# Second expert layer: weights and activations loaded two chunks to a transfer

## The chip, the cores and the metric

One of the eight cores of a Trainium2 chip runs the whole program. The metric is the time of the device in microseconds. TensorE multiplies, ScalarE (ACT), VectorE (DVE) and GpSimd (POOL) prepare its operands, and SyncE (SP) issues nearly all transfers between HBM and SBUF.

## What is computed

A sequence of 512 tokens of width 1024 goes through two transformer blocks. The last part of the second block is a layer of experts: each token picks 8 x 16 of 16,384 experts. The reference, cut to that part:

```python
def peer_ffn(u, w_q, sub_keys, u_tab, v_tab):
    ...                                     # picks: expert (T, H, K), gates g (T, H, K)
    def chunk(args):
        xc, ec, gc = args
        act = jax.nn.gelu(jnp.einsum('cd,chkd->chk', xc, u_tab[ec]), approximate=False)
        return jnp.einsum('chk,chkd->cd', gc * act, v_tab[ec])
```

For 384 of the 512 tokens the kernel doesn't gather experts but computes all of them: h = gelu(x u^T) for every expert, times a gate that is zero where the expert wasn't picked, times the table v. The 16,384 experts are cut into 128 chunks of 128. The other 128 tokens gather their rows one pick at a time.

## The kernel before

The first expert layer (h = gelu of x times u) runs over 128 chunks and stores each chunk's h, 128 experts x 384 tokens, in HBM (`h_scratch`). The gates of all chunks stand in HBM too (`g_scratch`). The second expert layer, which the change touches, again runs over 128 chunks c:

- SyncE loads the chunk's activations into `h_raw` (`load_h`, lines 1986 to 1990) and its rows of the table into `v_raw` (`load_v`, lines 1982 to 1984). Both have four buffers, taken in turn (c % 4). Every eight chunks it loads the gates of eight chunks into `g_in` (`load_g`, lines 1992 to 1999), behind the loads of an eighth chunk.
- VectorE multiplies `h_raw` by its gates in place (`weighted`, line 2569). ACT rounds `h_raw` to the type that TensorE multiplies quickly, `h_hi` (line 2110), and VectorE takes the difference, `h_lo` (`weighted_low`, line 2573). The same is done for the weights: ACT makes `v_hi` (line 2101), POOL the difference `v_lo` (line 2105).
- TensorE multiplies low by high, high by low and high by high parts, 18 products of 512 columns a chunk (line 2372), and sums over all chunks in PSUM.
- Beside it POOL gathers rows of v for the other 128 tokens (line 2088), and VectorE adds them up (line 2585), about one a chunk.

Each engine runs its instructions in the order written, and semaphores tie the engines together. A load into a buffer of chunk c waits until the low part of chunk c - 4 is made (semaphores `v_lo` and `h_lo`, which begin at 4). `v_hi` waits for its load and for the products of chunk c - 4 (`out_done`). VectorE's order in the loop at lines 2590 to 2597 is `weighted(c + 1)`, then `weighted_low(c)`, then the picks.

SyncE's order is `peer_loads` (lines 2001 to 2030). The loads of chunks 0 to 3 stand in the loop of the first layer, one chunk a step, after step 120 (`FETCH_AT`), behind the load of u for four steps ahead (line 1965) and the store of h (line 1970). The other chunks follow in `fetch` (lines 2032 to 2037), four at a time, each time h, then v.

Of the kernel before, what the change touches and what calls it, by code (L numbers as in the profile page):

```python
# [8 lines left out]
F32 = mybir.dt.float32  # L9
# [3 lines left out]
ALU = mybir.AluOpType  # L13
ACT = mybir.ActivationFunctionType
AX_X = mybir.AxisListType.X

P = 128
# [3 lines left out]
NT = S - GT  # L21
D = 1024
# [97 lines left out]
def build_program(nc, io):  # L120
    with ExitStack() as ctx:
        sems = {}

        def sem(name):
            if name not in sems:
                sems[name] = ctx.enter_context(nc.semaphore(name))
            return sems[name]

        def at(name, shape, offset, dt=F32):
            return nc.alloc_sbuf_tensor_at(name, list(shape), dt, offset=offset)  # L130
# [90 lines left out]
        def wait(eng, *needs):  # L221
            for name, value in needs:
                if value > 0:
                    eng.wait_ge(sem(name), value)
# [4 lines left out]
        def load_blocks(sp, first, last):  # L229
            for g in range(first, last):  # L230

                sp.wait_ge(sem("lo_done"), g + 1)
                n = size_of(g)
                sp.dma_start(raw[g % 2][:, :n], io["w_small"][g, :, :n]).then_inc(sem(f"raw_loaded{g % 2}"), 16)
# [810 lines left out]
        def scr(kb):  # L1045
            return SCR + int(kb * KB)
# [783 lines left out]
        TG = 64  # L1830
# [4 lines left out]
        h_dram = nc.dram_tensor("h_scratch", (NK, P, NT), F32).ap()  # L1835
# [72 lines left out]
        h_act = [at(f"h_act{i}", [P, NT], WH + (8 + 2 * i) * KB) for i in range(2)]  # L1908
        u_bank = att_bank[2:4]

        v_raw = [at(f"v_raw{i}", [P, D], scr(32 + 4 * i)) for i in range(4)]
        v_hi = [at(f"v_hi{i}", [P, D], scr(48 + 4 * i), F32R) for i in range(4)]
        v_lo = [at(f"v_lo{i}", [P, D], scr(64 + 4 * i), F32R) for i in range(4)]
        g_in = [at(f"g_in{i}", [P, NG, OCT, TG], o) for i, o in enumerate((scr(80), scr(20)))]
        h_raw = [at(f"h_raw{i}", [P, NT], scr(92 + 1.5 * i)) for i in range(4)]
        h_hi = [at(f"h_hi{i}", [P, NT], scr(1.5 * i), F32R) for i in range(4)]
        h_lo = [at(f"h_lo{i}", [P, NT], scr(6 + 1.5 * i), F32R) for i in range(4)]
        gain_row = at("gain_row", [P, D], WH)
# [18 lines left out]
        FETCH_AT = PRE + MID + 8  # L1937
# [22 lines left out]
        def load_u(sp, c):  # L1960

            if c >= NK:
                return
            sp.wait_ge(sem("u_lo"), c + 1)
            sp.dma_start(u_raw[c % 4][:, :, :], io["expert_u"][c]).then_inc(sem(f"x_in_u_loaded{c % 4}"), 16)

        def store_h(sp, c):

            sp.wait_ge(sem("ge"), c + 3)
            sp.dma_start(h_dram[c], h_act[c % 2][:, :]).then_inc(sem(f"h_stored{c % 2}"), 16)  # L1970

        def store_g(sp, j, piece):

            sp.wait_ge(sem("g_free"), 3 + 4 * GB * (j + 1))
            octs = NK // OCT // GPIECES
            part = stage[j % 2][:, piece * octs * OCT:(piece + 1) * octs * OCT, :]
            sp.dma_start(g_dram[j, piece * octs:(piece + 1) * octs, 0:P].rearrange("n p c t -> p n c t"),
                         part.rearrange("p (n c) t -> p n c t", c=OCT)).then_inc(sem(f"g_out{j % 2}"), 16)
# [1 line left out]
        assert PRE % 4 == 0 and POST >= 8 and MID_STEP % 2 == 0 and NBATCH % MID_BATCHES == 0  # L1980

        def load_v(sp, c):
            sp.wait_ge(sem("v_lo"), c + 1)
            sp.dma_start(v_raw[c % 4][:, :], io["expert_v"][c]).then_inc(sem(f"v_loaded{c % 4}"), 16)

        def load_h(sp, c):

            sp.wait_ge(sem("h_lo"), c + 1)
            sp.wait_ge(sem(f"h_stored{c % 2}"), 32 + 16 * (c // 2))
            sp.dma_start(h_raw[c % 4][:, :], h_dram[c]).then_inc(sem(f"h_loaded{c % 4}"), 16)  # L1990

        def load_g(sp, o):

            if o == 1:
                sp.wait_ge(sem("dot_done"), P)
            if o >= 2:
                sp.wait_ge(sem("h_f"), 4 + OCT * (o - 1))
            sp.dma_start(g_in[o % 2][:, :, :, :], g_dram[:, o, 0:P].rearrange("g p c t -> p g c t"))\
              .then_inc(sem(f"g_loaded{o % 2}"), 16)

        def peer_loads(sp):

            sp.wait_ge(sem("ca_lo"), CA_H)
            sp.dma_start(subkeys[:, :], io["subkeys_t"].rearrange("p h n -> p (h n)")).then_inc(sem("single_loads"), 16)
            load_blocks(sp, LAYER["peer_q"]["block"] + 2, NB)

            sp.wait_ge(sem("lo_done"), NB + 1)
            load_u(sp, 0)
            load_u(sp, 1)
            sp.wait_ge(sem("lo_done"), NB + 2)  # L2010
            load_u(sp, 2)
            load_u(sp, 3)
            for c in range(NK):
                load_u(sp, c + 4)
                store_h(sp, c)
                j, step = divmod(c - PRE, MID // NG)
                if 1 <= j <= NG and step % 2 == 0 and step < 2 * GPIECES:
                    store_g(sp, j - 1, step // 2)
                if c == FETCH_AT:
                    wait(sp, ("g_out0", 16 * GPIECES * NG // 2), ("g_out1", 16 * GPIECES * NG // 2))  # L2020
                    load_g(sp, 0)
                if FETCH_AT < c <= FETCH_AT + 4:
                    load_h(sp, c - FETCH_AT - 1)
                    load_v(sp, c - FETCH_AT - 1)

            for i in range(1, QUADS):
                fetch(sp, i)
                if i == 2:
                    sp.wait_ge(sem("u_used"), 2 + NK)
                    sp.dma_start(gain_row[:, :], io["norm_final_rows"]).then_inc(sem("single_loads"), 16)  # L2030

        def fetch(sp, i):
            for n in range(4):
                load_h(sp, 4 * i + n)
                load_v(sp, 4 * i + n)
            if i % 2 and i + 1 < QUADS:
                load_g(sp, (i + 1) // 2)
# [58 lines left out]

        def split_v_hi(act, c):

            act.wait_ge(sem(f"v_loaded{c % 4}"), 16 * (c // 4 + 1))
            act.wait_ge(sem("out_done"), c + 1)  # L2100
            act.activation(v_hi[c % 4][:, :], v_raw[c % 4][:, :], ACT.Copy).then_inc(sem("v_hi"), 1)  # L2101

        def split_v_lo(pool, c):
            pool.wait_ge(sem("v_hi"), c + 1)
            pool.tensor_tensor(v_lo[c % 4][:, :], v_raw[c % 4][:, :], v_hi[c % 4][:, :].bitcast(F32), ALU.subtract)\  # L2105
                .then_inc(sem("v_lo"), 1)

        def split_h_hi(act, c):
            act.wait_ge(sem("h_f"), c + 5)
            act.activation(h_hi[c % 4][:, :], h_raw[c % 4][:, :], ACT.Copy).then_inc(sem("h_hi"), 1)  # L2110

        def block3_pool(pool):
            for b in range(LAYER["peer_q"]["block"] + 2, LAYER["peer_q"]["block"] + 4):
# [17 lines left out]
        def block3_act(act):  # L2131
# [92 lines left out]
            for c in range(PRE + MID, NK):  # L2224
                chunk(c)
                if c >= NK - 4:
                    split_v_hi(act, c - (NK - 4))
                    split_h_hi(act, c - (NK - 4))

            for c in range(4, NK):  # L2230
                split_v_hi(act, c)
                split_h_hi(act, c)
                if c == 5:
                    act.wait_ge(sem("dot_done"), P)
                    act.activation(dots[:, :], dots[:, :], ACT.Gelu).then_inc(sem("dot_done"), 1)
# [154 lines left out]
        def block3_dve(dve, chain):  # L2390
# [23 lines left out]
            for n in range(HC):  # L2414
# [5 lines left out]
                if n % 2:  # L2420

                    h = n // 2
# [138 lines left out]
            def weighted(c):  # L2561

                if c >= NK:
                    return
                dve.wait_ge(sem(f"h_loaded{c % 4}"), 16 * (c // 4 + 1))
                if c % OCT == 0:
                    dve.wait_ge(sem(f"g_loaded{c // OCT % 2}"), 16 * (c // (2 * OCT) + 1))
                h = h_raw[c % 4][:, :].rearrange("p (g t) -> p g t", t=TG)
                dve.tensor_tensor(h, h, g_in[c // OCT % 2][:, :, c % OCT, :], ALU.mult).then_inc(sem("h_f"), 1)  # L2569

            def weighted_low(c):
                dve.wait_ge(sem("h_hi"), c + 1)
                dve.tensor_tensor(h_lo[c % 4][:, :], h_raw[c % 4][:, :], h_hi[c % 4][:, :].bitcast(F32), ALU.subtract)\  # L2573
                   .then_inc(sem("h_lo"), 1)

            def picked(j):
# [10 lines left out]
                ins.then_inc(sem("vg_used"), 1)  # L2587

            weighted(0)
            for c in range(NK):  # L2590
                weighted(c + 1)
# [35 lines left out]
        @block.sync  # L2627
        def _(sp):
            sp.dma_start(params[:, :], io["params"]).then_inc(sem("single_loads"), 16)
            load_slices(sp)  # L2630
            block12_loads(sp, LAYER["peer_q"]["block"] + 2)
            peer_loads(sp)
            store_output(sp)
# [131 lines left out]
```

## Time and profile before

| | |
|---|---|
| time, median of 3 runs | 2447.86 us (2445.9 to 2449.64) |
| the profiled execution | 2447.47 us, its span 2445.7 us |
| busy: PE, POOL, DVE, ACT | 97%, 56%, 74%, 46% of the span |
| second expert layer on PE | first product at 1914.4 us, last one begun at 2436.9 us |
| granted TensorE clock | 0.992 of full speed over the span |
| HBM traffic | 194 GB/s over the span |

The page of the profile gives the busy time of each engine over the whole span; the rows that the prediction uses come from it and from narrower views of the same trace: stretches of time, single lines or tiles of the kernel, and the timeline, in which an instruction's idle time before it and what ended that stand in brackets.

### The profile page before, as it was taken

To read this page: it belongs to the slowest core of one execution; us is meant where nothing else is said; L and a number is where in the kernel's file an instruction comes from. 1 tells how busy PE (TensorE), PEld (TensorE's weight loads), DVE (VectorE), ACT (ScalarE), POOL (GpSimd) and SP (SyncE) were. 2 spreads that over 40 slices of the span, in tenths; PEclk is the share of its full clock that TensorE was granted. 3 is DMA by queue.
4 is the path that set the end of the run, shared out by engine and by line. 5 is a ranking of instruction groups with operands and counts; after the bars stand their busy time and mean duration, and the time that the engine had idled before them with its cause. 6 is when DMAs were issued, how large, how long until landed. Compare 5 with 4: busy or idle time off the path is not lost.

```text
span 2445.7 us, 32871 instructions
## 1 busy us (share of the span) xinstructions
PE 2373.1 (97%) x11991; PEld 2003.6 (82%) x11991; DVE 1801.7 (74%) x3041; ACT 1116.7 (46%) x2159; POOL 1374.8 (56%) x701
## 2 busy tenths in 40 slices
PE   8999999999999999999999989999999999999998
PEld 7766888888886666887889989999999888888887
DVE  5976685153226767564899958999994699999998
ACT  4246322222214555335534337888882333333333
POOL 4422455455432211434435756777777789889885
PEclk9999999999999999999999989999999999999999
DMA  4200222322521111222225657999999899999995
GB/s 158 86 18 18 95 94 83 107 103 75 185 88 52 36 36 53 103 104 104 87 75 164 200 191 254 344 351 356 355 352 379 328 370 378 370 356 366 360 359 206
DMA packets 152501, 476.61 MB, mean 195 GB/s; under 512 B 14768, under 2 KB 47920, under 8 KB 142000
## 3 DMA queue, kind: packets, MB, share of 16 engines
q1 hardware_dynamic: 115504, 340.69, 38.6%
q0 software_dynamic: 36864, 134.23, 15.1%
q8 instruction: 72, 1.18, 0.2%
q14 instruction: 61, 0.50, 0.1%
HBM read 422.44 MB, written 52.43 MB: 194 GB/s over the span
## 4 chain that ended last, share of the span: by engine, by line
PE 53%; DVE 26%; issue 9%; DMA 7%; POOL 2%; ACT 2%; SPq 0%; DVEq 0%; ACTq 0%; POOLq 0%
PE bank_pair L285 13%; PE bank_pair L287 13%; PE bank_pair L286 13%; DVE bank_pair L2585 4%; DMA h_raw<-h_scratch 4%; DVE h_lo L2573 3%; DVE cacc L540 2%; PE bank_pair L2341 2%; PE bank_pair L1426 1%; DVE stage L2520 1%; DVE one_hot L2469 1%; DMA v_raw<-expert_v 1%; PE bank_pair L1463 1%; PE bank_pair L762 1%; POOL w_lo L254 1%
## 5 line engine op out<-in xcount | busy, mean ns | idle before, releaser
L254 POOL TENSOR_TENSOR w_lo<-w_raw,w_hi 128x2048 fp32r<-128x2048 f32 (+3 forms) x94 | 411.0, 4373 | 577.4 <-ACT w_hi L249 577.4
L2049 POOL TENSOR_TENSOR u_lo<-u_raw,u_hi 128x1024 fp32r<-128x1024 f32 x128 | 315.1, 2462 | 183.1 <-ACT u_hi L2045 182.6
L285 PE MATMUL bank_pair<-uh,u_lo 128*128 128x384 f32 x1024 | 348.5, 340 | 11.7 <-POOL u_lo L2049 9.2
L286 PE MATMUL bank_pair<-ul,u_hi 128*128 128x384 f32 x1024 | 345.6, 338 | 0.0
L287 PE MATMUL bank_pair<-uh,u_hi 128*128 128x384 f32 x1024 | 345.5, 337 | 0.0
L2105 POOL TENSOR_TENSOR v_lo<-v_raw,v_hi 128x1024 fp32r<-128x1024 f32 x128 | 310.2, 2424 | 44.4 <-ACT v_hi L2101 43.0
L249 ACT ACTIVATE w_hi<-w_raw 128x2048 fp32r<-128x2048 f32 (+3 forms) x95 | 171.5, 1805 | 291.2 <-PE bank_pair L287 283.1
L2569 DVE TENSOR_TENSOR h_raw<-h_raw,g_in 128x384 f32<-128x384 f32 x128 | 257.1, 2009 | 36.9 <-DMA h_raw<-h_scratch 36.9
L2101 ACT ACTIVATE v_hi<-v_raw 128x1024 fp32r<-128x1024 f32 x128 | 135.8, 1061 | 270.5 <-PE bank_pair L2372 198.0
L285 PE MATMUL bank_pair<-xh,w_lo 128*128 128x512 f32 x624 | 245.3, 393 | 4.5 <-DVE sig L1715 2.0
L287 PE MATMUL bank_pair<-xh,w_hi 128*128 128x512 f32 x624 | 242.9, 389 | 0.0
L286 PE MATMUL bank_pair<-xl,w_hi 128*128 128x512 f32 x624 | 242.9, 389 | 0.0
L2372 PE MATMUL bank_pair<-v_lo,h_hi 128*128 128x512 f32 x768 | 236.6, 389 | 0.0
L2372 PE MATMUL bank_pair<-v_hi,h_hi 128*128 128x512 f32 x768 | 236.5, 389 | 0.0
L2372 PE MATMUL bank_pair<-v_hi,h_lo 128*128 128x512 f32 x768 | 236.4, 389 | 0.0
L2045 ACT ACTIVATE u_hi<-u_raw 128x1024 fp32r<-128x1024 f32 x128 | 135.4, 1058 | 213.2 <-PE bank_pair L287 189.2
L285 PEld LDWEIGHTS bank_pair<-uh,u_lo 128*128 128x128 f32 x1024 | 194.7, 190 | 16.0 <-POOL u_lo L2049 12.8
L286 PEld LDWEIGHTS bank_pair<-ul,u_hi 128*128 128x128 f32 x1024 | 194.9, 190 | 0.0
L287 PEld LDWEIGHTS bank_pair<-uh,u_hi 128*128 128x128 f32 x1024 | 194.5, 190 | 0.0
L2528 DVE CUSTOM_DVE_ANT_0 ug<-bank_pair,ug 128x1024 f32<-128x1024 f32 x128 | 151.3, 1219 | 35.5 <-DMA ug<-expert_u_rows,idx_u 35.5
L2372 PEld LDWEIGHTS bank_pair<-v_lo,h_hi 128*128 128x128 f32 x768 | 143.9, 188 | 30.5 <-issue 0.8
L2372 PEld LDWEIGHTS bank_pair<-v_hi,h_hi 128*128 128x128 f32 x768 | 144.2, 188 | 30.0
(457 smaller groups left out, 5309.3 us busy)
## 6 DMA issues: line engine op xcount, KB each, us to landing
w_raw<-w_small SPq DMA_DIRECT2D x77, 1024.0 KB, 4.8
u_raw<-expert_u SPq DMA_DIRECT2D x128, 512.0 KB, 5.5
v_raw<-expert_v SPq DMA_DIRECT2D x128, 512.0 KB, 7.4
h_scratch<-h_act SPq DMA_DIRECT2D x128, 192.0 KB, 4.1
g_scratch<-stage SPq DMA_DIRECT2D x24, 1024.0 KB, 7.0
g_in<-g_scratch SPq DMA_DIRECT2D x16, 1536.0 KB, 11.7
h_raw<-h_scratch SPq DMA_DIRECT2D x128, 192.0 KB, 6.4
w_raw<-w_small SPq DMA_DIRECT2D x8, 768.0 KB, 4.1
```

What stands on the lines that cost most here:

```text
L249: act.activation(wh[g % 2][:, :n], raw[g % 2][:, :n], ACT.Copy).then_inc(sem("hi_done"), 1)
L254: pool.tensor_tensor(wl[g % 2][:, :n], raw[g % 2][:, :n], wh[g % 2][:, :n].bitcast(F32), ALU.subtract).then_inc(sem("lo_done"), 1)
L285: pe.matmul(out, al, bh, start=(k == 0), stop=False)
L286: pe.matmul(out, ah, bl, start=False, stop=False)
L287: last = pe.matmul(out, ah, bh, start=False, stop=(k == len(pairs) - 1))
L2045: act.activation(u_hi[c % 2][:, :, :], u_raw[c % 4][:, :, :], ACT.Copy).then_inc(sem("u_hi"), 1)
L2049: pool.tensor_tensor(u_lo[c % 2][:, :, :], u_raw[c % 4][:, :, :], u_hi[c % 2][:, :, :].bitcast(F32), ALU.subtract)\
L2101: act.activation(v_hi[c % 4][:, :], v_raw[c % 4][:, :], ACT.Copy).then_inc(sem("v_hi"), 1)
L2105: pool.tensor_tensor(v_lo[c % 4][:, :], v_raw[c % 4][:, :], v_hi[c % 4][:, :].bitcast(F32), ALU.subtract)\
L2372: last = pe.matmul(acc[tt][:, cols], h[s][:, tokens], v[s][:, cols], start=start and n == 0, stop=stop and n == 2)
L2528: dve.tensor_tensor_reduce(out=rows[:, :], in0=x_tok[:, :], in1=rows[:, :], scale=1.0, scalar=0.0, op0=ALU.mult, op1=ALU.add, accum_out=do ...
L2569: dve.tensor_tensor(h, h, g_in[c // OCT % 2][:, :, c % OCT, :], ALU.mult).then_inc(sem("h_f"), 1)
```

## The change

Two buffers of two chunks each take the place of four buffers of one, at the same addresses. One transfer loads two chunks of v, another two chunks of h. A load waits for the low parts of both chunks that lay in its buffers. The first layer's loop issues the pairs at steps 121 and 123. The instructions that compute read halves of the pairs, and wait for the pair's semaphore.

```diff
--- before.py
+++ after.py
@@ -1908,11 +1908,13 @@
         h_act = [at(f"h_act{i}", [P, NT], WH + (8 + 2 * i) * KB) for i in range(2)]
         u_bank = att_bank[2:4]
 
-        v_raw = [at(f"v_raw{i}", [P, D], scr(32 + 4 * i)) for i in range(4)]
+        v_pair = [at(f"v_pair{i}", [P, 2, D], scr(32 + 8 * i)) for i in range(2)]
+        v_raw = [v_pair[i // 2][:, i % 2, :] for i in range(4)]
         v_hi = [at(f"v_hi{i}", [P, D], scr(48 + 4 * i), F32R) for i in range(4)]
         v_lo = [at(f"v_lo{i}", [P, D], scr(64 + 4 * i), F32R) for i in range(4)]
         g_in = [at(f"g_in{i}", [P, NG, OCT, TG], o) for i, o in enumerate((scr(80), scr(20)))]
-        h_raw = [at(f"h_raw{i}", [P, NT], scr(92 + 1.5 * i)) for i in range(4)]
+        h_pair = [at(f"h_pair{i}", [P, 2, NT], scr(92 + 3 * i)) for i in range(2)]
+        h_raw = [h_pair[i // 2][:, i % 2, :] for i in range(4)]
         h_hi = [at(f"h_hi{i}", [P, NT], scr(1.5 * i), F32R) for i in range(4)]
         h_lo = [at(f"h_lo{i}", [P, NT], scr(6 + 1.5 * i), F32R) for i in range(4)]
         gain_row = at("gain_row", [P, D], WH)
@@ -1980,14 +1982,17 @@
         assert PRE % 4 == 0 and POST >= 8 and MID_STEP % 2 == 0 and NBATCH % MID_BATCHES == 0
 
         def load_v(sp, c):
-            sp.wait_ge(sem("v_lo"), c + 1)
-            sp.dma_start(v_raw[c % 4][:, :], io["expert_v"][c]).then_inc(sem(f"v_loaded{c % 4}"), 16)
+            sp.wait_ge(sem("v_lo"), c + 2)
+            sp.dma_start(v_pair[c // 2 % 2][:, :, :], io["expert_v"][c:c + 2].rearrange("c p d -> p c d"))\
+              .then_inc(sem(f"v_loaded{c // 2 % 2}"), 16)
 
         def load_h(sp, c):
 
-            sp.wait_ge(sem("h_lo"), c + 1)
-            sp.wait_ge(sem(f"h_stored{c % 2}"), 32 + 16 * (c // 2))
-            sp.dma_start(h_raw[c % 4][:, :], h_dram[c]).then_inc(sem(f"h_loaded{c % 4}"), 16)
+            sp.wait_ge(sem("h_lo"), c + 2)
+            for i in range(c, c + 2):
+                sp.wait_ge(sem(f"h_stored{i % 2}"), 32 + 16 * (i // 2))
+            sp.dma_start(h_pair[c // 2 % 2][:, :, :], h_dram[c:c + 2].rearrange("c p t -> p c t"))\
+              .then_inc(sem(f"h_loaded{c // 2 % 2}"), 16)
 
         def load_g(sp, o):
 
@@ -2019,7 +2024,7 @@
                 if c == FETCH_AT:
                     wait(sp, ("g_out0", 16 * GPIECES * NG // 2), ("g_out1", 16 * GPIECES * NG // 2))
                     load_g(sp, 0)
-                if FETCH_AT < c <= FETCH_AT + 4:
+                if c in (FETCH_AT + 1, FETCH_AT + 3):
                     load_h(sp, c - FETCH_AT - 1)
                     load_v(sp, c - FETCH_AT - 1)
 
@@ -2030,7 +2035,7 @@
                     sp.dma_start(gain_row[:, :], io["norm_final_rows"]).then_inc(sem("single_loads"), 16)
 
         def fetch(sp, i):
-            for n in range(4):
+            for n in range(0, 4, 2):
                 load_h(sp, 4 * i + n)
                 load_v(sp, 4 * i + n)
             if i % 2 and i + 1 < QUADS:
@@ -2096,18 +2101,18 @@
 
         def split_v_hi(act, c):
 
-            act.wait_ge(sem(f"v_loaded{c % 4}"), 16 * (c // 4 + 1))
+            act.wait_ge(sem(f"v_loaded{c // 2 % 2}"), 16 * (c // 4 + 1))
             act.wait_ge(sem("out_done"), c + 1)
-            act.activation(v_hi[c % 4][:, :], v_raw[c % 4][:, :], ACT.Copy).then_inc(sem("v_hi"), 1)
+            act.activation(v_hi[c % 4][:, :], v_raw[c % 4], ACT.Copy).then_inc(sem("v_hi"), 1)
 
         def split_v_lo(pool, c):
             pool.wait_ge(sem("v_hi"), c + 1)
-            pool.tensor_tensor(v_lo[c % 4][:, :], v_raw[c % 4][:, :], v_hi[c % 4][:, :].bitcast(F32), ALU.subtract)\
+            pool.tensor_tensor(v_lo[c % 4][:, :], v_raw[c % 4], v_hi[c % 4][:, :].bitcast(F32), ALU.subtract)\
                 .then_inc(sem("v_lo"), 1)
 
         def split_h_hi(act, c):
             act.wait_ge(sem("h_f"), c + 5)
-            act.activation(h_hi[c % 4][:, :], h_raw[c % 4][:, :], ACT.Copy).then_inc(sem("h_hi"), 1)
+            act.activation(h_hi[c % 4][:, :], h_raw[c % 4], ACT.Copy).then_inc(sem("h_hi"), 1)
 
         def block3_pool(pool):
             for b in range(LAYER["peer_q"]["block"] + 2, LAYER["peer_q"]["block"] + 4):
@@ -2562,15 +2567,15 @@
 
                 if c >= NK:
                     return
-                dve.wait_ge(sem(f"h_loaded{c % 4}"), 16 * (c // 4 + 1))
+                dve.wait_ge(sem(f"h_loaded{c // 2 % 2}"), 16 * (c // 4 + 1))
                 if c % OCT == 0:
                     dve.wait_ge(sem(f"g_loaded{c // OCT % 2}"), 16 * (c // (2 * OCT) + 1))
-                h = h_raw[c % 4][:, :].rearrange("p (g t) -> p g t", t=TG)
+                h = h_raw[c % 4].rearrange("p (g t) -> p g t", t=TG)
                 dve.tensor_tensor(h, h, g_in[c // OCT % 2][:, :, c % OCT, :], ALU.mult).then_inc(sem("h_f"), 1)
 
             def weighted_low(c):
                 dve.wait_ge(sem("h_hi"), c + 1)
-                dve.tensor_tensor(h_lo[c % 4][:, :], h_raw[c % 4][:, :], h_hi[c % 4][:, :].bitcast(F32), ALU.subtract)\
+                dve.tensor_tensor(h_lo[c % 4][:, :], h_raw[c % 4], h_hi[c % 4][:, :].bitcast(F32), ALU.subtract)\
                    .then_inc(sem("h_lo"), 1)
 
             def picked(j):
```

## Rows read from the trace of the kernel before

**Rows 1.** The page: the span and TensorE's busy time

```profile
span 2445.7 us, 32871 instructions
...
PE 2373.1 (97%) x11991; PEld 2003.6 (82%) x11991; DVE 1801.7 (74%) x3041; ACT 1116.7 (46%) x2159; POOL 1374.8 (56%) x701
```

**Rows 2.** Stretches A:B: PE, PEld, DVE, ACT, POOL busy us, granted clock, DMA share, GB/s

```profile
1880.00:1915.00 35.00, 30.68 (x172) 29.31 (x171) 16.02 (x21) 13.79 (x20) 21.94 (x13) 1.00 0.87 344
1915.00:2437.00 522.00, 521.99 (x2303) 431.62 (x2301) 483.76 (x383) 191.90 (x259) 445.45 (x255) 1.00 0.94 347
2004.20:2035.90 31.70, 31.70 (x141) 26.27 (x140) 29.26 (x25) 12.57 (x16) 28.84 (x17) 1.00 1.01 377
```

**Rows 3.** Line 2372: min/median/max ns, first and last start

```profile
L2372 PE MATMUL bank_pair<-v_lo,h_hi x768: 389/389/468, 1914.4 to 2436.0; 128*128 128x512 f32 x192
...
L2372 PE MATMUL bank_pair<-v_hi,h_hi x768: 387/389/397, 1915.4 to 2436.9; 128*128 128x512 f32 x192
```

**Rows 4.** The page, DMA issues: count, KB each, median us to landing

```profile
v_raw<-expert_v SPq DMA_DIRECT2D x128, 512.0 KB, 7.4
...
g_in<-g_scratch SPq DMA_DIRECT2D x16, 1536.0 KB, 11.7
h_raw<-h_scratch SPq DMA_DIRECT2D x128, 192.0 KB, 6.4
```

**Rows 5.** Costliest groups, 1915 to 2437: busy us, mean ns, idle before

```profile
L2105 POOL TENSOR_TENSOR v_lo<-v_raw,v_hi 128x1024 fp32r<-128x1024 f32 x127 | 307.4, 2421 | 44.4 <-ACT v_hi L2101 43.0
...
L2088 POOL DMA_INDIRECT vg<-expert_v,idx_u x128 | 138.1, 1079 | 22.7 <-issue 12.1 <-PE bank_pair L287 2.2
L2101 ACT ACTIVATE v_hi<-v_raw 128x1024 fp32r<-128x1024 f32 x125 | 132.6, 1061 | 270.5 <-PE bank_pair L2372 198.0 <-DMA v_raw<-expert_v 72.5
```

**Rows 6.** Timeline, chunks 24 to 32: start us, us, instruction [idle before <-releaser]

```profile
2004.22 1.06 ACT L2101 ACTIVATE v_hi<-v_raw 128x1024 fp32r<-128x1024 f32 x1 [4.41 <-DMA v_raw<-expert_v]
...
2007.15 1.07 ACT L2101 ACTIVATE v_hi<-v_raw 128x1024 fp32r<-128x1024 f32 x1 [1.46 <-DMA v_raw<-expert_v]
...
2020.36 0.55 DVE L2573 TENSOR_TENSOR h_lo<-h_raw,h_hi 128x384 fp32r<-128x384 f32 x1
...
2020.93 0.32 SPq L1990 DMA_DIRECT2D h_raw<-h_scratch  x1
...
2021.78 0.43 SPq L1998 DMA_DIRECT2D g_in<-g_scratch  x1
...
2034.74 0.56 DVE L2569 TENSOR_TENSOR h_raw<-h_raw,g_in 128x384 f32<-128x384 f32 x1 [1.58 <-DMA h_raw<-h_scratch]
...
2035.91 1.06 ACT L2101 ACTIVATE v_hi<-v_raw 128x1024 fp32r<-128x1024 f32 x1 [3.86 <-DMA v_raw<-expert_v]
```

**Rows 7.** Timeline: chunks 40 and 48, the starts of the next two octets

```profile
2068.06 1.06 ACT L2101 ACTIVATE v_hi<-v_raw 128x1024 fp32r<-128x1024 f32 x1 [4.54 <-DMA v_raw<-expert_v]
...
2099.04 1.06 ACT L2101 ACTIVATE v_hi<-v_raw 128x1024 fp32r<-128x1024 f32 x1 [2.88 <-DMA v_raw<-expert_v]
```

**Rows 8.** Tile v_raw, 2021.2 to 2021.4 (chunk 31's load): issue to landing

```profile
DMA to landing us min/median/max: 6.3/6.3/6.3
```

**Rows 9.** Tile v_raw, 2115 to 2180 (16 loads): issue to landing

```profile
DMA to landing us min/median/max: 5.0/6.9/11.4
```

**Rows 10.** Timeline: chunks 8 and 9

```profile
1941.10 1.06 ACT L2101 ACTIVATE v_hi<-v_raw 128x1024 fp32r<-128x1024 f32 x1 [7.10 <-DMA v_raw<-expert_v]
...
1942.25 2.40 POOL L2105 TENSOR_TENSOR v_lo<-v_raw,v_hi 128x1024 fp32r<-128x1024 f32 x1 [0.77 <-ACT v_hi L2101]
...
1944.03 1.06 ACT L2101 ACTIVATE v_hi<-v_raw 128x1024 fp32r<-128x1024 f32 x1 [1.45 <-DMA v_raw<-expert_v]
```

**Rows 11.** Timeline: the first layer's chunk 126, its load and who waits

```profile
1888.58 0.43 SPq L1965 DMA_DIRECT2D u_raw<-expert_u  x1
...
1902.21 1.06 ACT L2045 ACTIVATE u_hi<-u_raw 128x1024 fp32r<-128x1024 f32 x1 [4.06 <-DMA u_raw<-expert_u]
...
1906.00 0.44 PE L285 MATMUL bank_pair<-uh,u_lo 128*128 128x384 f32 x1 [2.08 <-POOL u_lo L2049]
```


## The prediction

> **What bounds the kernel now.** I read the page first: of a span of 2445.7 us TensorE is busy for 2373.1 [rows 1], so only some 73 us of the span can be won by feeding it better. The change touches the second expert layer, so next comes the table of stretches. From 1915 to 2437 TensorE is busy 521.99 of 522.00 us at a granted clock of 1.00, the upper of its two levels, 2.4 GHz [rows 2]. Line 2372 gives that stretch its exact ends: first product at 1914.4, last one begun at 2436.9, 389 ns long [rows 3]. That is 522.9 us for 128 chunks, 4.085 us for one and 32.7 us for eight. Eight chunks, which share one load of gates (g), are called an octet here; chunks are counted from 0, and a load of g is issued right behind the weights of the last chunk of an octet.
>
> So no transfer, and no engine but TensorE, sets the time of this stage today. A faster load can give nothing here. What matters is how much spare time the loads have, because a change of loads can only cost it. That is read where the pipeline runs as fast as it can: at chunks 24, 40 and 48 the activation that splits the weights was idle until its transfer landed, at 2004.22, 2068.06 and 2099.04 [rows 6, 7], and chunk 32 did the same at 2035.91 [rows 6]. The three octets between took 31.7, 32.2 and 31.0 us, 31.6 in the mean. The DMA engines were busy all that time (share 1.01, 377 GB/s) [rows 2]. So the chain that feeds TensorE needs 31.6 us of an octet's 32.7: about 1.1 us of spare time, 3%.
>
> One octet of that chain, from rows 6: the weights of chunk 24 land at 2004.22. Four chunks then go through ACT (1.06 us, once) and POOL, whose subtract (2.42) and gather (1.08) follow each other, some 3.7 us a chunk with the gaps [rows 5]. VectorE's last subtract of chunk 27 ends at 2020.36 + 0.55 = 2020.91, and SyncE, which waited for it, issues the load of chunk 31's activations at 2020.93, its weights 0.37 us behind, then g at 2021.78. Chunk 31's weights land 6.3 us after their issue [rows 8]; behind them in the same queue come g, chunk 32's activations (multiplied from 2034.74 on) and its weights, which end the octet at 2035.91.
>
> **What the change removes and adds.** Half of the issues of two loads go away: 64 + 64 of them, each 0.3 to 0.5 us of SyncE [rows 6, 11]. SyncE computes nothing and mostly waits, so that is worth nothing. The bytes stay: 512 KB and 192 KB a chunk, 0.72 MB together, and 1536 KB of g an octet [rows 4]. Compute instructions are the same in number, shape and place.
>
> What it adds is lateness. A pair's load waits until both buffers of the pair two before are given back. For the odd chunk that is the wait of today; for the even chunk it is one chunk, some 3.7 to 4.1 us, later. Queued behind that wait on SyncE are the pair's weights and g; waiting for them are VectorE's multiply (line 2569) and ACT's split (line 2101). VectorE's order makes it worse: the multiply of chunk c + 1 stands ahead of the last subtract of chunk c, so the subtract that frees a pair waits for the landing of the next pair. Only one pair ahead of the one in work can be under way, where three chunks are today. And a pair counts as landed when its second chunk has landed.
>
> **The chain after, term by term.** Its first part, from the landing at the start of an octet to VectorE's subtract of the fourth chunk, stays. Two terms grow.
> - The end of the octet's loads. Chunk 8m + 6 now comes together with 8m + 7, from a queue that has run nearly empty. No row shows such a pair; the nearest is a single load of weights that met little: 5.0 us at least [rows 9], 5.4 with the 0.37 behind the activations. The second chunk's 0.72 MB add between 1.9 us (at 377 GB/s) and 2.9 us (next term): 7.3 to 8.3, against 6.3 + 0.37 = 6.7 today [rows 8]. So +0.6 to +1.6; I take 1.0, near the middle, since nothing tells the two apart.
> - The start of the next octet. Its first split must now wait for chunk 8m + 1 as well. Today that lands 2.93 us after 8m (2007.15 against 2004.22 [rows 6], and 1944.03 against 1941.10 [rows 10]). At the queue's whole rate 0.72 MB take 1.9. I take 2.4, midway: the 2.9 were seen with the DMA engines full, and a longer octet leaves them some air.
>
> The octet becomes 31.6 + 1.0 + 2.4 = 35.0 us, 2.3 over TensorE's 32.7: the chain becomes the bound and TensorE stands still 2.3 us at the first chunk of each octet. From both sides: 31.0 + 0.6 + 1.9 = 33.5 (0.8 over) and 32.2 + 1.6 + 2.9 = 36.7 (4.0 over).
>
> How often: chunks 16, 24, ... 120 are 14 starts of an octet, 14 x 2.3 = 32.2 us (11 to 56). At chunk 8 there is still some lead: its split ends at 1942.25 + 2.40 = 1944.65, TensorE takes it at 1914.4 + 8 x 4.085 = 1947.1, so 2.4 of the 3.4 are covered and 1.0 is lost (0 to 2).
>
> The end of the first layer loses too. There the loads of chunk 1 (0.72 MB) now stand ahead of the first layer's load for its chunk 126, issued at 1888.58; ACT sat idle until that landed at 1902.21, and TensorE 2.08 us behind it [rows 11]. So nothing covers that load: 0.72 MB at that stretch's 344 GB/s [rows 2] are 2.1 us (0 if the order in the queue matters less than I think, 3 at most). The load of chunk 127 stands behind the same bytes as before.
>
> Sum: 32.2 + 1.0 + 2.1 = 35.3 us. The profiled execution took 2447.47 us, 1.8 more than its span and within 0.4 of the median of the runs (2447.86); 2447.5 + 35.3 = 2482.8, so 2483. The ends: 11 + 0 + 0 gives 2458, 56 + 2 + 3 gives 2508.
>
> **Rivals.** Nothing is lost: larger transfers drain faster, and the chain stays under 32.7 us. For it: 64 transfers fewer of each kind wait for their own start and end, and over the stage the weights' split waits for TensorE (198.0 us) more than for its loads (72.5) [rows 5]. Against it: it would have to take 2.3 us off an octet of 35.0 through which the same bytes must pass, and where the DMA engines were saturated they were so with single chunks. Decided by the landing of a pair: if its second chunk adds 0.5 us at either place, the octet is 31.6 + 2 x 0.5 = 32.6 and the time is 2447 to 2452. It can't be much below: TensorE's stage has no idle time. The Trainium skill, "DMA: Bandwidth & Descriptors", section "Measured (HBM→SBUF, 128 partitions, SWDGE, issued from GpSimd)", speaks for this rival and against my forecast: it advises transfers of 1 MiB or more, and tells of a fixed cost of about 2 us for each in the section "Anatomy of one DMA". By that page's cost, as an estimate, two saved transfers on the chain in each of its two places would be worth up to 8 us an octet, and the time would be TensorE's 2447. The trace speaks against it: a share of 1.01 [rows 2] leaves no gaps between transfers in which such a cost could lie.
>
> More is lost: the loop of two pairs binds also where no g is in the way. A pair lands; ACT, two subtracts of POOL with a gather between and VectorE's two operations take 1.06 + 3.7 + 2.4 + 1.0 = 8.2; then the next pair of the same buffers lands 7.3 to 8.3 later: 15.5 to 16.5 against 16.34 for four chunks. If pairs land in 9 to 10 us, as single weights do behind g (up to 11.4 [rows 9]), that adds 1 to 2 us an octet, 14 to 28 in all: 2497 to 2511.
>
> **Chances.** The forecast (chain of the octet, once each octet) 0.66; nothing lost 0.18; more lost 0.16. The predicted time is that of the first. The range of 8 in 10 takes its bounds, 2458 and 2508, and most of the case above: 2456 to 2511. About 0.2%, 4.9 us, is what a measurement of this kernel can tell from no change. Faster by more would need 4.9 us from a stage without idle time: 0.03. Within 0.2%: the first rival's remainder, 0.15. Slower: 0.82.
>
> **What would show it.** Line 2372 then has waits of about 2 us at every eighth chunk where it has none; the stage from its first to its last product grows from 522.9 to some 556 us; ACT's idle time for the weights grows at those chunks, while TensorE's releases no longer end most of its waits; the DMA share of the stage falls below 0.94, since the engines run empty between pairs. The forecast is wrong if line 2372 stays without gaps (first rival), or has them at every fourth chunk (second), or if the time goes where none of these terms stands.

## The result and the profile after

The changed kernel takes 2503.1 us (median of 8 runs, 2493.1 to 2512.6), the kernel before beside it 2447.3 (8 runs, 2443.4 to 2451.6). The ratio is 1.0226, with a 95% interval from 1.0207 to 1.0244: about 55 us lost. The forecast was 2483, so the direction and the range held, and the size of the loss did not: 35 us were foreseen. The profiled execution took 2504.67 us, 57.2 more than that of the kernel before; the terms below are terms of these 57.2.

The page of the kernel after, its span, TensorE's busy time and the three loads (count, KB each, median us from issue to landing):

```profile
span 2502.9 us, 32679 instructions
...
PE 2394.4 (96%) x11991; PEld 2011.2 (80%) x11991; DVE 1791.6 (72%) x3041; ACT 1111.2 (44%) x2159; POOL 1373.2 (55%) x701
...
v_pair<-expert_v SPq DMA_DIRECT2D x64, 1024.0 KB, 7.4
...
g_in<-g_scratch SPq DMA_DIRECT2D x16, 1536.0 KB, 13.5
h_pair<-h_scratch SPq DMA_DIRECT2D x64, 384.0 KB, 5.2
```

A pair of weights lands as soon after its issue as a single chunk did, in 7.4 us [rows 4]. Read alone, that looks like a gain: twice the bytes in the same time. The time is lost before the issue and behind it. And g takes 13.5 us where it took 11.7.

Stretches of the kernel after (A:B, TensorE, its weight loads, VectorE, ACT, POOL busy us, granted clock, DMA share, GB/s): the whole second layer, and its octet from chunk 24 to 32:

```profile
1920.40:2493.30 572.90, 539.19 (x2306) 436.29 (x2304) 471.71 (x383) 186.87 (x259) 444.24 (x255) 0.98 0.86 316
2021.10:2057.40 36.30, 33.55 (x147) 26.76 (x146) 31.36 (x24) 11.52 (x16) 28.77 (x17) 1.00 0.91 332
```

The layer took 522.9 us and now takes 572.8, and its DMA share fell from 0.94 to 0.86 [rows 2]. The octet that was full of transfers (1.01) is at 0.91, and took 36.4 us instead of 31.7. Line 2377 is the product. It stood at line 2372, where TensorE was busy for 521.99 of 522.00 us [rows 2, 3]; now it waits, and the view shows who is late, each with us and times:

```profile
L2377 PE MATMUL bank_pair<-v_lo,h_hi x768: 387/389/766, 1920.4 to 2491.9; 128*128 128x512 f32 x192
...
L2377 PE MATMUL bank_pair<-v_hi,h_hi x768: 387/389/632, 1921.4 to 2492.8; 128*128 128x512 f32 x192
...
  POOL v_lo L2110: 37.6, 16
  DVE h_lo L2578: 33.6, 20
```

The two sums may not be added: a wait of the product and one of its weight load can be the same one. By chunk, of the time over 4.085 us 33.9 us lie just ahead of the first products of the 15 chunks 8, 16, ... 120, 11.8 within those chunks (some 10 of it in six that ran at half clock, see the last section), and little elsewhere (1.6 ahead of the last two). ACT's split of the weights waits for its load alone; of the 198.0 us for TensorE [rows 5] nothing is left:

```profile
ACT v_hi L2106 <- DMA v_pair<-expert_v: 293.9, 62, 9.8
```

One octet in order of time, chunks 24 to 32 (start us, us, instruction, in brackets the idle time before it and what ended it), to be laid beside [rows 6]:

```profile
2021.05 1.06 ACT L2106 ACTIVATE v_hi<-v_pair 128x1024 fp32r<-128x1024 f32 x1 [7.17 <-DMA v_pair<-expert_v]
...
2037.17 0.55 DVE L2578 TENSOR_TENSOR h_lo<-h_pair,h_hi 128x384 fp32r<-128x384 f32 x1
...
2037.74 0.36 SPq L1994 DMA_DIRECT2D h_pair<-h_scratch  x1
...
2038.67 0.47 SPq L2003 DMA_DIRECT2D g_in<-g_scratch  x1
...
2045.93 1.06 ACT L2106 ACTIVATE v_hi<-v_pair 128x1024 fp32r<-128x1024 f32 x1 [4.89 <-DMA v_pair<-expert_v]
...
2053.55 0.56 DVE L2574 TENSOR_TENSOR h_pair<-h_pair,g_in 128x384 f32<-128x384 f32 x1 [1.99 <-DMA h_pair<-h_scratch]
...
2057.43 1.06 ACT L2106 ACTIVATE v_hi<-v_pair 128x1024 fp32r<-128x1024 f32 x1 [6.97 <-DMA v_pair<-expert_v]
...
2061.49 0.70 PE L2377 MATMUL bank_pair<-v_lo,h_hi 128*128 128x512 f32 x2 [2.40 <-DVE h_lo L2578]
```

Chunk 24's pair lands at 2021.05. VectorE gives chunk 27's buffer back at 2037.72, and only then go out the activations and weights of chunks 30 and 31, and g behind them. That pair lands at 2045.93, g at 2052.4 (13.7 us after its issue), chunk 32's activations at 2053.55, its weights with chunk 33's at 2057.43. Then TensorE has waited 2.40 us. This is the forecast's chain, and it is longer than TensorE's 32.7 us at every octet.

### The profile page after: what moved, and what is told of

It is laid out like the page before. It is cut to its first block, busy times and chain, and to the rows that moved or that the text cites. A ratio compares the mean times of both kernels' runs of the same rounds, so it can differ in the third digit from the quotient of the medians.

```text
span 2502.9 us, 32679 instructions
## 1 busy us (share of the span) xinstructions
PE 2394.4 (96%) x11991; PEld 2011.2 (80%) x11991; DVE 1791.6 (72%) x3041; ACT 1111.2 (44%) x2159; POOL 1373.2 (55%) x701
## 4 chain that ended last, share of the span: by engine, by line
PE 52%; DVE 23%; DMA 12%; issue 8%; ACT 2%; POOL 2%; SPq 1%; ACTq 0%; DVEq 0%; POOLq 0%
PE bank_pair L285 13%; PE bank_pair L287 13%; PE bank_pair L286 13%; DMA v_pair<-expert_v 9%; DVE bank_pair L2590 3%; DVE cacc L540 2%; DVE h_lo L2578 2%; DMA h_pair<-h_scratch 2%; PE bank_pair L2346 2%; DMA u_raw<-expert_u 1%; PE bank_pair L1426 1%; PE bank_pair L762 1%; DVE stage L2525 1%; DVE one_hot L2474 1%; PE bank_pair L1463 1%
## 5 line engine op out<-in xcount | busy, mean ns | idle before, releaser
L2110 POOL TENSOR_TENSOR v_lo<-v_pair,v_hi 128x1024 fp32r<-128x1024 f32 x128 | 310.5, 2427 | 96.6 <-ACT v_hi L2106 94.9
L2377 PE MATMUL bank_pair<-v_lo,h_hi 128*128 128x512 f32 x768 | 242.7, 397 | 33.6 <-DVE h_lo L2578 33.6
L2106 ACT ACTIVATE v_hi<-v_pair 128x1024 fp32r<-128x1024 f32 x128 | 134.7, 1053 | 293.9 <-DMA v_pair<-expert_v 293.9
L2574 DVE TENSOR_TENSOR h_pair<-h_pair,g_in 128x384 f32<-128x384 f32 x128 | 193.8, 1515 | 51.7 <-DMA h_pair<-h_scratch 51.1
L2578 DVE TENSOR_TENSOR h_lo<-h_pair,h_hi 128x384 fp32r<-128x384 f32 x128 | 145.2, 1134 | 49.3 <-ACT h_hi L2115 49.2
## 6 DMA issues: line engine op xcount, KB each, us to landing
g_in<-g_scratch SPq DMA_DIRECT2D x16, 1536.0 KB, 13.5
```

Of the source, the lines that this page charges most:

```text
L2110: pool.tensor_tensor(v_lo[c % 4][:, :], v_raw[c % 4], v_hi[c % 4][:, :].bitcast(F32), ALU.subtract)\
L2377: last = pe.matmul(acc[tt][:, cols], h[s][:, tokens], v[s][:, cols], start=start and n == 0, stop=stop and n == 2)
L2578: dve.tensor_tensor(h_lo[c % 4][:, :], h_raw[c % 4], h_hi[c % 4][:, :].bitcast(F32), ALU.subtract)\
```

## The experiments

Terms of an octet are means over the 14 octets from chunk 8 to 120, read from the timeline as in the passage above, from landing to landing. "TensorE's octet" is the same from product to product. 8m stands for the first chunk of an octet.

**Lateness without pairs.** Single loads, but each waits for the buffer that a pair would wait for.

```
-            sp.wait_ge(sem("v_lo"), c + 1)          # load_v, and h_lo in load_h
+            sp.wait_ge(sem("v_lo"), c // 2 * 2 + 2)
```

> The kernel before, with one change: the loads stay one chunk to a transfer, each with its own landing, but chunk 2k's load waits as the pair's does, until the buffers of both chunks 2k - 4 and 2k - 3 are given back. So it has the changed kernel's lateness without its joint landing. Theory A (the octet's chain: a pair that lands together costs 2.5 us at the start of each octet, the late issue 1.0 us at its end): the octet is 35.9 - 2.5 = 33.4 us, 0.7 over TensorE's 32.7, so +10 us, 2452 to 2465. Rival B (the late issue alone is what costs): the time of the changed kernel, 2495 to 2510. Rival C (large transfers as such are slower): that of the kernel before, 2445 to 2451.

Measured: 2471.6 us (2467.1 to 2480.4), ratio 1.0107 (1.0072 to 1.0141), some 26 us lost; TensorE's octet 33.8, the layer 543.0. The waits of its product:

```profile
  DVE h_lo L2573: 13.8, 14
  POOL v_lo L2105: 12.0, 8
```

That lies between the two expectations, 6.6 us over the upper end of A. Being late by a chunk is about half of the loss; the other half comes with the joint landing. Its weights of chunk 8m landed 2.0 us behind the activations, with 8m + 1 another 3.1 later, where a pair takes 4.0 for both. A had the octet 0.4 too short, and left out the 2.6 us at chunk 8 and 1.7 at the last chunks. And g took 7.0 us behind the weights ahead of it, as long as with pairs (6.8; before, 6.3): late issues alone lengthen it.

**The weights alone in pairs; the activations alone in pairs.** Each of the two has one half of the diff.

> The changed kernel with the weights in pairs alone; activations one chunk to a transfer into four buffers as before. Theory A: at the start of an octet the first split still waits for the second chunk's 512 KB (1.8 to 2.2 of the 2.5 us), the late issue of the weights stays: the octet is some 34.7 to 35.4, +2.0 to +2.7 us for each of 14, with 2 to 5 at the edges: 2478 to 2492. Rival B (the late issue of the activations and VectorE's multiply behind it are what costs): 2447 to 2460.

> The changed kernel with the activations in pairs alone; weights one chunk to a transfer into four buffers as before, though the even chunk's stand behind the pair's wait on SyncE. Theory A: the first split of an octet waits for 192 KB more (0.5 us), the late issue stays: octet 32.5 to 33.5, 2447 to 2462. Rival B (late activations cost most): 2480 to 2505.

Measured: weights in pairs 2483.4 us (2479.7 to 2487.0), ratio 1.0139 (1.0111 to 1.0166), TensorE's octet 34.6. Activations in pairs 2480.3 (2479.4 to 2484.9), ratio 1.0137 (1.0111 to 1.0163), octet 34.9. The waits of the product, first for the weights in pairs:

```profile
  POOL v_lo L2109: 25.1, 14
  DVE h_lo L2577: 20.4, 16
```

and for the activations in pairs:

```profile
  DVE h_lo L2578: 21.1, 19
  POOL v_lo L2110: 9.0, 9
```

The first went as A had it (its octet 0.1 under A's). The second refutes its A, which gave the activations next to nothing: either half costs 35 to 38 us, and both together 55. With the activations alone in pairs the time over 4.085 us a chunk stands at two places, 16.3 us ahead of chunks 8m + 7 and 12.4 ahead of 8m: VectorE's subtract of chunk 8m + 7 stands behind its multiply of 8m + 8, and this now waits for a pair that lies behind g. The single weights come later as well, since their issues stand on SyncE behind the pair's wait.

**VectorE's order turned.** In the changed kernel, the subtract of a chunk goes ahead of the multiply of the next.

```
-                weighted(c + 1)
                 weighted_low(c)
+                weighted(c + 1)
```

> The changed kernel with VectorE's order in the loop turned round: the subtract of chunk c stands before the multiply of chunk c + 1, so that a pair is given back without waiting for the next pair's landing. Theory A (that order is part of the chain, at the pairs in the middle of an octet): pairs are issued 1 to 3 us earlier, octet 34 to 35, 2475 to 2495. Rival B (the chain runs through POOL's subtracts and the DMA queue alone, so VectorE's order is hidden): 2498 to 2508, as the changed kernel. Rival D (the turned order makes VectorE wait for ACT's rounding before each multiply, and costs more than it gives): over 2510.

Measured: 2500.5 us (2496.4 to 2507.6), ratio 1.0215 (1.0182 to 1.0248), within the spread of the changed kernel. Waits of the product:

```profile
  POOL v_lo L2110: 42.1, 18
  DVE h_lo L2578: 36.2, 18
```

Rival B: with both loads in pairs the order costs nothing. What is gained ahead of the last pair's issue is waited for behind it: from landing to issue 15.2 us against 15.5 in the changed kernel, from issue to landing 8.6 against 7.9.

**A third pair of buffers.** The changed kernel, with a third buffer for pairs of weights and of activations, in room that the first layer has given back; a load waits for the pair three before.

```
-        v_pair = [at(f"v_pair{i}", [P, 2, D], scr(32 + 8 * i)) for i in range(2)]
+        v_pair = [at(f"v_pair{i}", [P, 2, D], o) for i, o in enumerate((scr(32), scr(40), RAW))]
...
-            sp.wait_ge(sem("v_lo"), c + 2)
+            sp.wait_ge(sem("v_lo"), max(c, 1))
```

> The changed kernel with a third pair of buffers for weights and for activations, in the first layer's u buffers, which are free by then. Pairs still land together; they are asked for two chunks earlier than single chunks were in the kernel before. Theory A (the harm is the late return with only two pairs; a joint landing costs nothing once it is asked for early enough): the feeding chain goes back under TensorE's 32.7 us an octet, 2447 to 2456, with up to 4 us of that at the end of the first layer. Rival B (the joint landing costs 2.5 us an octet however early it is asked for): 2470 to 2490. Rival C (large transfers as such slow the queue): 2490 or more.

Measured: 2451.5 us (2446.3 to 2472.8, of nine executions five from 2446.3 to 2451.5 and four from 2468.4 on), ratio 1.0052 (1.0023 to 1.0082). In its profiled execution the layer takes 522.5 us and its product waits for no data. The stretch of that layer, and what ACT's split waits for:

```profile
1914.60:2437.20 522.60, 522.52 (x2306) 432.29 (x2304) 504.38 (x386) 191.29 (x262) 444.67 (x255) 1.00 0.93 348
```

```profile
ACT v_hi L2106 <- PE bank_pair L2377: 277.2, 109, 2.9
```

Theory A: the same bytes in the same transfers of 1 MB, and TensorE is the bound again. The loss is one of look-ahead, not of transfers of that size. It is no faster than the kernel before, which TensorE bounds already. The four longer executions are a case of their own (last experiment).

**Without g.** The changed kernel, leaving out 14 of the 16 loads of g: the gates of chunks 0 to 15 serve for all later ones.

```
-            if i % 2 and i + 1 < QUADS:
-                load_g(sp, (i + 1) // 2)
+            if i == 1:
+                load_g(sp, 1)
```

> The changed kernel without the loads of g of the octets 2 to 15: the multiplies there use the gates that lie in the buffers, so this leaves out 14 of 16 transfers of 1536 KB. Theory A (the chain binds once an octet, through g): TensorE's waits at every eighth chunk go; two pairs need 15.5 to 16.5 us against 16.3, so the stage is 523 to 530 us and the time 2448 to 2462. Rival B (the loop of two pairs binds without g too): waits at every fourth chunk, 2465 to 2490.

Measured: 2459.9 us (2457.8 to 2460.7), ratio 1.0052 (1.0035 to 1.0069); the layer takes 531.0 us.

```profile
  POOL v_lo L2110: 6.7, 5
  DVE h_lo L2578: 6.0, 6
```

As A said, but for a layer 1 us over its upper end. Most of these waits are near chunks 8 to 12, behind the one load of g that is left. So the loop of two pairs alone keeps pace with TensorE, by little; g within the loop is what breaks it.

**g elsewhere.** The changed kernel, with g issued four chunks earlier.

```
-            if i % 2 and i + 1 < QUADS:
-                load_g(sp, (i + 1) // 2)
+            if i == 1:
+                load_g(sp, 1)
+            elif i % 2 == 0 and i // 2 + 1 < NK // OCT:
+                load_g(sp, i // 2 + 1)
```

> The changed kernel with each octet's g (from octet 2 on) issued half an octet earlier, behind the first four chunks of the octet before instead of the last four, so that it doesn't stand between the last pair of one octet and the first of the next. Bytes, transfers and waits on buffers are the same. Theory A (the place of g in the chain is what makes two pairs too few): the two terms of the chain that grew no longer add to g's transit, the octet falls to 32.7 to 34, 2450 to 2472. Rival B (the DMA queue's bytes bind, wherever g stands): 2495 to 2508.

Measured: 2501.3 us (2499.2 to 2505.4), ratio 1.0226 (1.0209 to 1.0243); octet 36.0. Two products of it, the first of chunk 20 and of chunk 28, and the waits:

```profile
2004.27 0.70 PE L2379 MATMUL bank_pair<-v_lo,h_hi 128*128 128x512 f32 x2 [2.39 <-DVE h_lo L2580]
...
2041.55 0.70 PE L2379 MATMUL bank_pair<-v_lo,h_hi 128*128 128x512 f32 x2 [2.70 <-DVE h_lo L2580]
```

```profile
  POOL v_lo L2112: 42.5, 21
  DVE h_lo L2580: 34.8, 22
```

A fell, and nothing was won: the waits moved from chunks 8m (2.9 us in all) to 8m + 4 (29.6 us). B gave the number, but its reason, that the bytes themselves bind, does not stand beside the third pair of buffers, where the same bytes pass in 32.6 us an octet. With two pairs there is always one under way and one in work; at both places that were tried g is ahead of the next pair, so its whole transit lies on the loop.

**Without gathers.** The changed kernel, leaving out 120 of the 128 gathers of weight rows; VectorE adds the first eight again and again.

```
-                pool.wait_ge(sem("vg_used"), j - len(vg) + 1)
+                return
```

> The changed kernel without 120 of the 128 gathers of the second layer: the picks read what lies in the eight buffers, so this leaves out 63 MB of transfers and POOL's time for issuing them. Theory A (g's transit is long in the changed kernel, 6.8 us behind the last pair, because two gathers share the DMA engines with it): g lands 4 to 5 us behind the last pair of its octet; with POOL faster too, the octet falls under 32.7 and TensorE's waits go, 2445 to 2455. Rival B (g's transit is set by its own 2 KB rows, not by what shares the engines): g still lands 6 to 7 us behind the pair.

One execution: 2450.6 us; g lands 4.5 us behind the pair ahead of it, the octet takes 32.3 us, the layer 526.9. Waits of the product:

```profile
  POOL v_lo L2110: 2.9, 2
  DVE h_lo L2578: 2.2, 2
```

As A said: what makes g's transit long are the gathers that share the DMA engines with it (6.8 us with them, 4.5 without). In the changed kernel's 6.5 us of that transit at chunk 24 they moved 1.05 MB, in the 5.4 us of the kernel before 0.73 MB; in the mean of the 14 octets it is 1.04 against 0.86 MB. How much of the shorter octet is due to g is not shown: without gathers POOL is also free of their 1.08 us each.

**Pairs one chunk later in the first layer.** The two first pairs are issued behind the first layer's load for its chunk 126.

```
-                if c in (FETCH_AT + 1, FETCH_AT + 3):
+                if c in (FETCH_AT + 2, FETCH_AT + 4):
```

> The changed kernel with the first two pairs issued one step of the first layer later, so that the first layer's load for its chunk 126 stands ahead of the first pair as it did before. Theory A (the pair in front of that load costs 2 us): TensorE's wait before chunk 126, 3.87 us in the changed kernel's trace and 2.08 before, falls to 2.1 or less; the time falls by 1.5 to 3 us, which one look can't tell; the trace can. Rival B (that load is late for other reasons): the wait stays 3 to 4 us.

One execution: 2503.7 us. First-layer products, of the changed kernel before its chunk 126, and here before chunks 125 and 126:

```profile
1910.41 0.45 PE L285 MATMUL bank_pair<-uh,u_lo 128*128 128x384 f32 x1 [3.87 <-POOL u_lo L2054]
```

```profile
1899.89 0.45 PE L285 MATMUL bank_pair<-uh,u_lo 128*128 128x384 f32 x1 [2.43 <-POOL u_lo L2054]
...
1904.16 0.33 PE L285 MATMUL bank_pair<-uh,u_lo 128*128 128x384 f32 x1
```

The wait before chunk 126 is gone, as A said, and stands before 125 instead. Over chunks 119 to 127 the waits sum to 7.5 us, against 7.8 in the changed kernel and 6.4 before it. The bytes of the pairs are waited for at one place or another.

**The third pair once more**, for its longer executions. The same kernel as above.

> The kernel with three pairs of buffers once more, for a second trace: five of its nine executions took 2446 to 2452 us, four 2468 to 2473. If this execution is one of the longer, its trace should show where the 20 us lie. Theory A (the pairs stall TensorE again in some executions): in the second expert layer, at the starts of octets. Rival B (they lie elsewhere): the second layer at 522 to 524 us in any execution.

One execution: 2461.1 us, between the two groups. From about chunk 9 to 70 a chunk takes 4.26 us, then 4.085 as before. Neither A nor B: the loads are hardly late there (ACT waits for weights for 3.3 us in all), and from chunk 11 to 70 the activations land over 5 us ahead of the multiply. Both stretches, then what ACT waited for over the layer, and two chunks of the slower one:

```profile
1950.10:2215.20 265.10, 263.35 (x1118) 204.72 (x1117) 264.68 (x191) 91.81 (x124) 231.89 (x129) 1.00 0.94 347
2223.40:2452.00 228.60, 228.60 (x1009) 189.06 (x1007) 224.95 (x175) 84.77 (x117) 187.19 (x107) 1.00 0.87 325
```

```profile
ACT h_hi L2115 <- DVE h_pair L2574: 182.2, 71, 5.0
```

```profile
2028.53 2.41 POOL L2110 TENSOR_TENSOR v_lo<-v_pair,v_hi 128x1024 fp32r<-128x1024 f32 x1
...
2028.81 2.56 DVE L2574 TENSOR_TENSOR h_pair<-h_pair,g_in 128x384 f32<-128x384 f32 x1
...
2032.95 2.81 POOL L2110 TENSOR_TENSOR v_lo<-v_pair,v_hi 128x1024 fp32r<-128x1024 f32 x1 [0.76 <-ACT v_hi L2106]
...
2033.42 2.76 DVE L2578 TENSOR_TENSOR h_lo<-h_pair,h_hi 128x384 fp32r<-128x384 f32 x1
...
2036.32 0.70 PE L2377 MATMUL bank_pair<-v_lo,h_hi 128*128 128x512 f32 x2
```

VectorE is the bound there. Its busy time, 264.68 of 265.10 us, does not show that, since the first execution has the same in the same stretch, where TensorE is busy throughout at 4.085 us a chunk:

```profile
1950.10:2215.20 265.10, 265.10 (x1171) 219.53 (x1170) 264.68 (x205) 98.37 (x133) 235.87 (x137) 1.00 0.99 369
```

What shows it is the product: it begins at 2036.32, 0.14 us after VectorE's subtract for it has ended (2033.42 + 2.76 = 2036.18), where in the first execution that subtract had ended some 7 us before. In one chunk the multiply, in the next the subtract stretches from 0.55 us to past the end of POOL's subtract, which itself takes 2.81 when the two begin together. How this rhythm begins and ends is open, and whether it makes the four executions from 2468.4 on was not seen in a trace of one of those.

## Why the prediction was right in kind and short in size

**The bound, and the spare time.** Right. An octet of the feeding chain had about 1 us to spare, and the change took over 4. TensorE's octet is 3.2 us over its 32.7, within the forecast's own ends of 0.8 and 4.0.

**The end of the octet's loads, +1.0.** Right: from the issue of the last pair to the landing of its weights 7.9 us, against 6.9 in the three octets of [rows 6, 7].

**The start of the next octet, +2.4.** Right: the weights land 4.0 us behind the activations, against 1.5 there: +2.5.

**The base of 31.6 us: the step that failed.** I carried g's transit and the chunks ahead of the issue over from three octets unchanged, and in g's transit those three were among the quick ones. Behind the last weights g took 5.5 us in them, but 6.3 in the mean of all 14 octets before, and 6.8 after: +1.3. The first part, from landing to issue, was 0.5 shorter. 31.6 - 0.5 + 1.0 + 1.3 + 2.5 = 35.9, and 35.9 is measured. That "a longer octet leaves them some air", as I wrote of the start of the next octet, does not hold for this stretch: over the octet the DMA share falls, but during g's transit it is 1.04. More bytes of gathers fall into it, 1.04 against 0.86 MB in the mean of 14; by my estimate at the 377 GB/s of [rows 2] those 0.18 MB are the 0.5 us between 6.3 and 6.8. The other 0.8 came with the choice of three octets. So 3.2 us an octet instead of 2.3: 45 us over 14 octets instead of 32, 13 of the 22 us that the forecast lacked.

**Chunk 8, 1.0.** It lost 2.6. Counted from the layer's first product, its weights landed 4.6 us later (1951.65 - 1920.4 against 1941.10 - 1914.4), where I had 3.4, and 2.0 of them were covered instead of 2.4.

**The last chunks, at nothing.** Not foreseen: from chunk 120 to the end the layer lost 2.0 us, of which 1.6 at the last two chunks. There TensorE waits for both before it begins either, and both now come at once.

**The end of the first layer, 2.1.** The wait before its chunk 126 went from 2.08 [rows 11] to 3.87, +1.8, about as counted. The layer's end is 6.0 us later all the same: chunk 126 then ran 1.6 longer at half clock (below), and this execution was 3.3 us late at chunk 112 already, where nothing of the change acts yet, so that part is none of its doing; chunks 119 to 127 together gained back 0.4 of the wait. With 1.3 us behind the last product, which I did not trace, this makes 45.3 + 2.6 + 2.0 + 6.0 + 1.3 = 57.2.

**VectorE's order makes it worse.** Wrong for the kernel as changed: turned round, nothing moves. By the waits it counts where the activations alone are in pairs; the order was not turned there.

**Nothing is lost, the first rival.** Fell: the pair's second chunk adds 1.0 and 2.5 us, not 0.5. The Trainium skill's advice of 1 MiB or more to a transfer ("DMA: Bandwidth & Descriptors", section "Measured (HBM→SBUF, 128 partitions, SWDGE, issued from GpSimd)", so for transfers that another engine issues than here) would have raised the rate. Measured, the layer's rate fell from 347 to 316 GB/s [rows 2], which is the same bytes over a longer time; for each busy share the DMA engines moved as much as before (347 / 0.94 = 369, 316 / 0.86 = 367), and the share fell. With a third pair the rate is 348, no more than with single chunks.

**More is lost, the second rival.** The time lies in its 2497 to 2511, but its mechanism fell: it put waits at every fourth chunk, also where no g is in the way. TensorE has none ahead of chunks 8m + 4, and without g the kernel takes 2459.9, with hardly a wait behind chunk 12.

## What to carry to other kernels

Giving buffers back in larger groups costs look-ahead even where room and bytes stay the same; before joining two transfers, add the time by which the first buffer is held longer and the time by which the first half lands later to the chain that feeds the bound engine, and see whether a further group of buffers is to be had. Take the terms of that chain from all its occurrences, not from the quickest, and above all for a transfer that shares the engines with another queue: when the chain stretches, more of that other traffic falls into it. Here a big load in a loop of two buffer groups cost its whole transit at both places where it was put. And a busy share near one does not show the bound: an engine that is held by another counts as busy.

## What the runs showed of the hardware that I had not expected

**TensorE's clock after short waits.** In the second layer before the granted clock was 1.00, 2.4 GHz, all through. After, it fell to 0.50, 1.2 GHz, six times in that layer, for 3.4 us each, beginning at the end of a wait of 2.1 to 3.1 us at the start of an octet (once 0.5 us before that end, else 0.3 to 1.3 behind it). The timeline of one, and its stretch in the columns of above:

```profile
2097.81 0.70 PE L2377 MATMUL bank_pair<-v_lo,h_hi 128*128 128x512 f32 x2 [2.84 <-DVE h_lo L2578]
...
2099.09 1.06 PE L2377 MATMUL bank_pair<-v_hi,h_hi 128*128 128x512 f32 x2
...
2102.23 0.63 PE L2377 MATMUL bank_pair<-v_lo,h_hi 128*128 128x512 f32 x2
```

```profile
2098.50:2101.90 3.40, 3.40 (x10) 2.65 (x9) 3.40 (x4) 1.61 (x3) 3.23 (x2) 0.50 0.51 159
```

Six times 3.4 us at half clock are some 10 of the 17 us by which TensorE's busy time in the layer grew (522.0 to 539.2) with the same products; the rest was not traced. It adds little to the sum: the feeding chain sets the octet, and a slower chunk only shortens the next wait. Octets with such a stretch took 36.2 us, those without 35.7, no more apart than octets are anyway. In the first layer, where one fell on chunk 126, it cost the 1.6 us. At chunks 8, 24, 32 and 120 waits of 2.2 to 2.6 us did not bring it; why some do and others do not is open.

**VectorE held by POOL.** The multiply that takes 0.55 us alone took 2.56 when POOL's subtract had begun 0.28 us ahead of it. It ended 0.43 us after that subtract (2028.81 + 2.56 = 2031.37 against 2028.53 + 2.41 = 2030.94), as if nearly all of it had run only there. The Trainium skill, "SBUF — State Buffer", section "Who interferes with whom", says as much: a VectorE instruction with two inputs in SBUF and a GpSimd instruction that reads SBUF exclude each other, and the second waits. The trace agrees, and adds the price: with a third pair of buffers this, not the loads, can become the bound, at 4.26 us a chunk against 4.085 (one execution).
